# Hybrid attention block on eight cores: roots ahead of the rows' tiles, near rows loaded in pairs, a third place for key weights, some turns moved, two last products on GpSimd

## The chip, the cores and the metric

The kernel runs on the 8 cores of one Trainium2 chip, each with its own share of the rows and no traffic between cores. The metric is the device time of one launch in microseconds, which is that of the slowest core. Each core has TensorE (PE, with its weight loads PEld), VectorE (DVE), ScalarE (ACT), GpSimd (POOL) and SyncE (SP), which here only asks for transfers.

## The reference

One layer of a streaming encoder with 1024 positions, width 2048, all in float32: an RMS norm, one combined projection, three groups of attention heads, a gate, an output projection with the residual, and a last RMS norm.

```python
hn = rms_norm(h, g_norm[layer])
proj = hn @ w_in[layer]
(aq, ak, av, bq, bk, bv, iq, ik, iw, cq, gate) = jnp.split(proj, split_points, axis=-1)
oa = sliding_window_sink_attention(aq, ak, av, sinks[layer], rel_bias)     # 16 heads of 64, chunks c-2..c
ob = indexed_sparse_attention(bq, bk, bv, iq, ik, iw, rel_bias)            # 4 heads of 128, the 256 best keys by an index score
mk, mv = jnp.split(rms_norm(mem, g_mem[layer]) @ w_mem_kv[layer], [C_WIDTH], axis=-1)
oc = memory_cross_attention(cq, mk, mv)                                    # 4 heads of 128, 256 memory rows
y = jnp.concatenate([oa, ob, oc], axis=-1) * jax.nn.silu(gate)
h = h + y @ w_out[layer]
return rms_norm(h, g_final)
```

(The calls are shortened: the heads' shapes are left out.)

## The kernel before

Each core owns two chunks of 64 rows (128 rows, "own rows") and needs 256 "near rows" ahead of them for the sliding window; its sparse attention looks at all 1024 rows. Float32 products are made from two parts: a tile x is split into x_hi (ScalarE, a copy rounded to fp32r) and x_lo = x - x_hi (VectorE, for some weight tiles GpSimd), and TensorE adds hi·hi, lo·hi and hi·lo (`three`, lines 1486 to 1493).

The order of the work is a list written out by `plan()`. Every engine walks through the same list, and semaphores tie them together:

- **Q, 16 entries**: projections of own and near rows: index queries, keys and values of the window, and the sparse queries bq. Each entry takes a weight tile of 514 KB and 192 KB of turned rows (own and near together, `xw_raw`, 4 places). SP asks for both. ScalarE squares the rows (`xw_square`), VectorE adds the squares (`wsq_add`).
- **After Q**: the sums of squares give `wms`; ScalarE takes the root, VectorE refines its inverse (`inverse_root`) and makes `rs`; ScalarE scales bq, the index queries and weights (L871 to L874); TensorE turns bq (`turn`, L1506) into a bank; VectorE copies it to `bqT` (L1259). Only then can q 0 run.
- **IK, 16 entries, with q and S between**: all 1024 rows come as 16 tiles of 512 KB into `x_raw` (3 places, asked for 3 entries ahead). Each is split (`x_high`, `x_low`), squared and added (`x_square`, `x_add`), and gives the index keys. q k multiplies bqT with a tile of key weights of 256 KB (`wk_raw`, 2 places: tile k waits until q k-2 is done); S k multiplies the result with the rows' tile k.
- **O, 56 entries, in groups between q and S**: own rows against aq, both halves of the gate, and cq. Meanwhile VectorE finds the 256th largest score bit by bit (`choose`, 32 rounds, each a count over 1024 values into `count_junk`).
- **Turns**: at O 52 the window's keys are turned (`KZ_AT`), at O 54 the window's queries (`AQ_AT`), one entry into MK cq (`CQ_AT`, into bank 6, where the first turned probabilities also go).
- **MK and MV, 16 each**: keys and values of the memory, with the window attention beside it (logits, exponentials, turn, values, gate, turn for each pair of heads).
- **T, U and V**: output products (T), with cross attention and the sparse softmax beside the first of them; chosen rows against the probabilities (U); their values (V).
- **End**: output columns 0 to 1023 are complete four T entries before the last. `residual` adds the rows, VectorE multiplies the first 1024 columns with the last norm's gain (L1464), ScalarE sums squares, and the root scales all columns before four stores.

Weight tiles come into `w_raw` (5 places) and are split into `w_hi` and `w_lo` (4 places). A tile is split when the walk reaches the entry after the last use of the place that it takes. An engine's instructions run in its own order, so a split stands behind whatever that engine has ahead of it at that entry. Likewise SP asks in its own order: a wait for one place holds up all later requests. 

Of the kernel before, what the change touches and what calls it, by code (L numbers as in the profile page):

```python
# [111 lines left out]
NRAW, NW, NX, NXW, NRING, NMT = 5, 4, 3, 4, 12, 4  # L112
# [84 lines left out]
KZ_AT, AQ_AT = AT["O", 52], AT["O", 54]  # L197
# [8 lines left out]
CONSTS = 96  # L206
# [25 lines left out]
BQ_AT, IQ_AT, OWN_SCALED_AT = AT["q", 0], AT["IK", 3], AT["IK", 0]  # L232
BQ_COPY_AT, IQ_COPY_AT = AT["IK", 1], AT["IK", 2]
# [173 lines left out]
def hybrid_layer(nc, xT, xwT, x_rows, x_own, memT, mem_rows, gains, w_stream, sinks, rel_bias, one_hot, picks_in, free_in, g_final,  # L407
# [3 lines left out]
    with ctx:  # L411
# [82 lines left out]
        count_junk = at("count_junk", [P, SEQ], BF16, B + 8 * KB)  # L494
        sq_junk = at("sq_junk", [P, PIECE], BF16, B + 10 * KB)
# [93 lines left out]
        def _(sp):  # L589
            def tile(t):  # L590
# [1431 lines left out]
```

## Time and profile before

| | |
|---|---|
| runs | 460.68 us median of 3 (459.46 to 465.94) |
| profiled execution | 461.01 us, span of its slowest core 459.2 us |
| spans of the cores | 449.3, 453.7, 454.1, 447.9, 446.7, 452.3, 453.6, 459.2 us |
| busy on core 7 | PE 416.5, DVE 332.4, ACT 284.4, POOL 88.9 us |
| granted TensorE clock, mean of the cores | 0.973 to 0.984 |

All rows of this document are from core 7, the slowest. A row of the timeline gives start, duration, engine, source line and operation, then in brackets how long the engine had been idle before it and what ended that. The idle time in brackets is what a reader should look at: the same work waits either for another engine or for a transfer.

### The profile page before, as it was taken

What the parts mean: (1) busy time and instruction counts of PE and PEld (TensorE: products, weight loads), DVE (VectorE), ACT (ScalarE), POOL (GpSimd) and SP (SyncE); (2) the same over time, 40 slices, a digit from 0 to 9 for tenths busy, and PEclk for the clock granted to TensorE, in tenths of its full rate; (3) what the DMA queues carried; (4) which work ended last, traced back from release to release, by engine and by line L of the source; (5) the groups of instructions that cost most, each with busy time, mean ns of one, the idle gap of its engine ahead of it and who ended that gap; (6) DMA issues with size and microseconds to landing.
All of it is one profiled execution on the core that took longest, in us unless ns stands there. A gap on an engine that the chain in (4) does not pass through costs nothing. (4 is left out here: it accounts for less than half of the span.)

```text
span 459.2 us, 7013 instructions; the slowest of 8 cores (446.7 to 459.2 us)
## 1 busy us (share of the span) xinstructions
PE 416.5 (91%) x2536; PEld 360.2 (78%) x2536; DVE 332.4 (72%) x656; ACT 284.4 (62%) x439; POOL 88.9 (19%) x44
## 2 busy tenths in 40 slices
PE   5999668998969989998988799999997999999992
PEld 5798547996757878886876598998886899999971
DVE  3899898956438978999879878755787854443484
ACT  6797888845217576586579586654678744333363
POOL 0000000000006868876763000004000000000000
PEclk8899979999998999999999999999998999999998
DMA  8999467859786998889888994562675899633942
GB/s 212 301 308 304 144 213 228 261 138 238 148 268 158 290 324 295 269 244 304 239 299 221 264 390 160 169 190 95 211 247 190 233 297 375 190 136 96 360 142 91
DMA packets 39492, 106.07 MB, mean 231 GB/s; under 512 B 5090, under 2 KB 14578, under 8 KB 39458
## 3 DMA queue, kind: packets, MB, share of 16 engines
q1 hardware_dynamic: 38258, 102.92, 72.9%
q10 hardware_dynamic: 1200, 2.70, 2.5%
q8 instruction: 20, 0.33, 0.3%
q14 instruction: 14, 0.11, 0.1%
HBM read 103.85 MB, written 3.39 MB: 234 GB/s over the span
## 5 line engine op out<-in xcount | busy, mean ns | idle before, releaser
L793 ACT ACTIVATE w_hi<-w_raw 128x1024 fp32r<-128x1024 f32 (+1 forms) x136 | 143.2, 1058 | 100.8 <-PE bank L1492 57.3
L1112 DVE TENSOR_TENSOR w_lo<-w_raw,w_hi 128x1024 fp32r<-128x1024 f32 (+1 forms) x104 | 135.3, 1305 | 81.0 <-ACT w_hi L793 80.8
L732 POOL TENSOR_TENSOR w_lo<-w_raw,w_hi 128x1024 fp32r<-128x1024 f32 x32 | 76.9, 2420 | 161.9 <-DVE w_lo L1112 151.9
L1488 PE MATMUL bank<-w_hi,own_hi 128*128 128x512 f32 (+1 forms) x160 | 54.7, 391 | 8.7 <-DVE w_lo L1112 4.9
L1492 PE MATMUL bank<-w_hi,own_lo 128*128 128x512 f32 (+1 forms) x160 | 52.6, 377 | 0.0
L1490 PE MATMUL bank<-w_lo,own_hi 128*128 128x512 f32 (+1 forms) x160 | 52.5, 377 | 0.0
L1488 PEld LDWEIGHTS bank<-w_hi,own_hi 128*128 128x128 f32 x160 | 29.6, 193 | 18.5 <-issue 5.9
L1488 PE MATMUL bank<-q_hi,hn_hi 128*128 128x256 f32 (+2 forms) x128 | 40.5, 316 | 0.0
L1165 DVE TENSOR_SCALAR_CACHE_REDUCE count_junk<-W,cand 128x1024 bf16<-128x1024 f32 x31 | 39.5, 1273 | 0.5
L1490 PE MATMUL bank<-q_lo,hn_hi 128*128 128x256 f32 (+2 forms) x128 | 38.6, 301 | 0.0
L1492 PE MATMUL bank<-q_hi,hn_lo 128*128 128x256 f32 (+2 forms) x128 | 38.5, 301 | 0.0
L1488 PE MATMUL bank<-PTB_hi,w_hi 128*128 128x256 f32 (+1 forms) x128 | 38.0, 297 | 0.0
L1490 PE MATMUL bank<-PTB_lo,w_hi 128*128 128x256 f32 (+1 forms) x128 | 38.0, 297 | 0.0
L1492 PE MATMUL bank<-PTB_hi,w_lo 128*128 128x256 f32 (+1 forms) x128 | 37.8, 295 | 0.0
L1490 PEld LDWEIGHTS bank<-w_lo,own_hi 128*128 128x128 f32 x160 | 30.8, 193 | 5.7
L1492 PEld LDWEIGHTS bank<-w_hi,own_lo 128*128 128x128 f32 x160 | 30.8, 193 | 5.6
L1488 PE MATMUL bank<-w_hi,yT_hi 128*128 128x512 f32 x64 | 27.4, 428 | 1.8 <-DVE w_lo L1112 1.5
L1488 PEld LDWEIGHTS bank<-q_hi,hn_hi 128*128 128x128 f32 x128 | 25.0, 196 | 1.3 <-DVE q_lo L1203 0.5
L1490 PEld LDWEIGHTS bank<-q_lo,hn_hi 128*128 128x128 f32 x128 | 25.0, 195 | 1.3 <-issue 0.5
L1492 PE MATMUL bank<-w_hi,yT_lo 128*128 128x512 f32 x64 | 25.5, 399 | 0.0
L1492 PEld LDWEIGHTS bank<-q_hi,hn_lo 128*128 128x128 f32 x128 | 24.9, 195 | 0.7
L1490 PE MATMUL bank<-w_lo,yT_hi 128*128 128x512 f32 x64 | 25.4, 397 | 0.0
(262 smaller groups left out, 903.5 us busy)
## 6 DMA issues: line engine op xcount, KB each, us to landing
w_raw<-w_stream SPq DMA_DIRECT2D x105, 512.0 KB, 6.0
w_raw<-w_stream SPq DMA_DIRECT2D x16, 514.0 KB, 8.2
x_raw<-x_turned SPq DMA_DIRECT2D x16, 512.0 KB, 5.0
w_raw<-x_rows SPq DMA_DIRECT2D x16, 512.0 KB, 6.4
wk_raw<-w_stream SPq DMA_DIRECT2D x16, 256.0 KB, 5.6
xw_raw<-x_near_turned SPq DMA_DIRECT2D x16, 192.0 KB, 7.0
xn_raw<-mem_rows ACTq DMA_DIRECT2D x4, 512.0 KB, 8.0
memT_raw<-mem_turned SPq DMA_DIRECT2D x16, 128.0 KB, 7.3
```

Of the source, the lines that this page charges most:

```text
L732: pool.tensor_tensor(w_lo[:, ring_of(t), 0:w], raw_of(t, 0, w), w_hi[:, ring_of(t), 0:w].bitcast(F32), ALU.subtract)\
L793: act.activation(w_hi[:, ring_of(t), 0:w], raw_of(t, 0, w), ACT.Copy).then_inc(s.w_high, 1)
L1112: dve.tensor_tensor(dst, raw, hi.bitcast(F32), ALU.subtract).then_inc(s.w_low_dve, 1)
L1165: dve.tensor_scalar(count_junk[:, :], W[:, :], now.bitcast(F32), 0.0, ALU.is_ge, ALU.add, accum_out=count).then_inc(s.narrowed, 1)
L1488: pe.matmul(d, hi, r, start=start, stop=False)
L1490: pe.matmul(d, hi, r, start=False, stop=False)
L1492: last = pe.matmul(d, lo, r, start=False, stop=stop)
```

## The change

1. *Roots first.* After Q, VectorE makes `wms` and the inverse roots right behind the first row tile's low part; ScalarE takes the root between the high part and the square of the second tile, and scales bq, index queries and weights ahead of the third tile. bq is turned at IK 1 (`BQ_AT`) rather than q 0.
2. *Near rows in pairs.* Two k tiles in one transfer of 384 KB, 8 rather than 16 transfers, 6 places rather than 4.
3. *Constants.* Seven small loads (table, one-hot matrix, sinks, masks) go from SP's queue, where they stood between Q 2 and Q 4, to GpSimd's, ahead of all its work, with a semaphore of their own.
4. *Third place for key weights*, used by q 11 and q 14. The scratch outputs `count_junk` and `sq_junk` become 8-bit to make room.
5. *Turns.* `KZ_AT` and `AQ_AT` one entry earlier; cq is turned into bank 7, and its wait goes from the first turn of probabilities to the first product with values, two entries later.
6. *Sparse softmax.* The exponentials of the second pair of heads come one entry after those of the first.
7. *Last norm.* The products L1464 go to GpSimd.

```diff
-NRAW, NW, NX, NXW, NRING, NMT = 5, 4, 3, 4, 12, 4
+NRAW, NW, NX, NXW, NRING, NMT = 5, 4, 3, 6, 12, 4
+WK_PLACE = [k % 2 if k < 9 else (1, 0, 2)[(k - 9) % 3] for k in range(KT)]
-KZ_AT, AQ_AT = AT["O", 52], AT["O", 54]
+KZ_AT, AQ_AT = AT["O", 51], AT["O", 53]
-B_EXP_AT, B_SUM_AT = B_S_AT[1] + 2, B_S_AT[1] + 4
+B_EXP_AT, B_SUM_AT = [B_S_AT[1] + 2, B_S_AT[1] + 3], B_S_AT[1] + 4
-BQ_AT, IQ_AT, OWN_SCALED_AT = AT["q", 0], AT["IK", 3], AT["IK", 0]
+BQ_AT, IQ_AT, IQ_COPY_AT = AT["IK", 1], AT["IK", 3], AT["IK", 2]
-        count_junk = at("count_junk", [P, SEQ], BF16, B + 8 * KB)
-        sq_junk = at("sq_junk", [P, PIECE], BF16, B + 10 * KB)
+        count_junk = at("count_junk", [P, SEQ], U8, B + 8 * KB)
+        wk_third = at("wk_third", [P, 512], F32, B + 10 * KB)
+        sq_junk = at("sq_junk", [P, PIECE], U8, B + 9 * KB)
@@ SP
-                    if k >= 2:
-                        sp.wait_ge(s.w_used, AT["q", k - 2] + 1)
-                    sp.dma_start(wk_raw[:, k % 2, :], src).then_inc(sem, 16)
+                    if WK_PLACE[k] in WK_PLACE[:k]:
+                        gone = max(j for j in range(k) if WK_PLACE[j] == WK_PLACE[k])
+                        sp.wait_ge(s.w_used, AT["q", gone] + 1)
+                    elif WK_PLACE[k] == 2:
+                        sp.wait_ge(s.idx_added, IH)
+                    sp.dma_start(wk(k), src).then_inc(sem, 16)
-            def xw_tile(k):
+            def xw_tiles(pair):
+                k, place = 2 * pair, 2 * pair % NXW
                 if k >= NXW:
-                    sp.wait_ge(s.xw_low, 2 * (k - NXW) + 2)
-                    sp.wait_ge(s.wsq_done, k - NXW + 1)
-                sp.dma_start(xw_raw[:, k % NXW, :], xwT[k]).then_inc(s.xw_loaded[k % NXW], 16)
+                    sp.wait_ge(s.xw_low, 2 * (k - NXW) + 4)
+                    sp.wait_ge(s.wsq_done, k - NXW + 2)
+                sp.dma_start(xw_raw[:, place:place + 2, :].rearrange("p a b -> p (a b)"), xwT[pair]).then_inc(s.xw_loaded[place // 2], 16)
-                if kind == "Q":
-                    xw_tile(i)
+                if kind == "Q" and i % 2 == 0:
+                    xw_tiles(i // 2)
...
@@ GpSimd
+            pool.dma_start(rel_s[:, :], rel_bias).then_inc(s.table_loaded, 16)
+            pool.dma_start(one_hot_s[:, :], one_hot).then_inc(s.table_loaded, 16)
+            pool.dma_start(sink[:, :], sinks.to_broadcast([P, AH])).then_inc(s.core_loaded, 16)
...
+            pool.wait_ge(s.gf_loaded, 32)
+            for c in range(EARLY):
+                a, z = FINAL[c][0:2]
+                pool.wait_ge(s.h_ready, c + 1)
+                pool.tensor_tensor(out_s[:, a:z], h_res[:, a:z], gf_b[:, a:z], ALU.mult).then_inc(s.hg_ready, 1)
@@ TensorE
-                    turn(bank[6], [cq[:, P * b:P * b + P] for b in range(4)], s.cq_turned)
+                    turn(bank[7], [cq[:, P * b:P * b + P] for b in range(4)], s.cq_turned)
...
                         if j == 0:
-                            pe.wait_ge(s.own_evac, 4)
+                            pe.wait_ge(s.cqT_ready, 1)
...
                         if j == 0:
-                            pe.wait_ge(s.cqT_ready, 1)
+                            pe.wait_ge(s.aqT_low, 2)
```

VectorE's order after Q, before. `hn_lo` is a row tile's low part (tiles 0 to 3 here), `xsq_sum` adds its squares, `wms` to `rs` are the roots, `bqT` copies the turned queries, `akv` scales the window's keys and values:

```order
L1096 SCALAR_TENSOR_TENSOR hn_lo<-x_raw,gT,hn_hi 128x1024 x2
L1103 TENSOR_TENSOR xsq_sum<-xsq_sum,xsq 128x1024
L1096 SCALAR_TENSOR_TENSOR hn_lo<-x_raw,gT,hn_hi 128x1024
L1103 TENSOR_TENSOR xsq_sum<-xsq_sum,xsq 128x1024
L1252 TENSOR_SCALAR wms<-bank 128x3
L1138 RECIPROCAL wrstd<-wrms 128x3
```

Some rows of the refinement later, still before:

```order
L1255 TENSOR_SCALAR rs<-wrstd 128x1 x4
L1096 SCALAR_TENSOR_TENSOR hn_lo<-x_raw,gT,hn_hi 128x1024
L1103 TENSOR_TENSOR xsq_sum<-xsq_sum,xsq 128x1024
L1259 COPY bqT<-bank 128x512
L1261 TENSOR_SCALAR akv<-bank,wrstd 128x256 x3
```

The same place now, from the refinement's last row on:

```order
L1155 SCALAR_TENSOR_TENSOR wrstd<-wfix,wrstd 128x3
L1265 TENSOR_SCALAR rs<-wrstd 128x1 x4
L1111 SCALAR_TENSOR_TENSOR hn_lo<-x_raw,gT,hn_hi 128x1024
L1269 COPY bqT<-bank 128x512
L1271 TENSOR_SCALAR akv<-bank,wrstd 128x256 x3
L1118 TENSOR_TENSOR xsq_sum<-xsq_sum,xsq 128x1024
L1111 SCALAR_TENSOR_TENSOR hn_lo<-x_raw,gT,hn_hi 128x1024
L1118 TENSOR_TENSOR xsq_sum<-xsq_sum,xsq 128x1024
L1111 SCALAR_TENSOR_TENSOR hn_lo<-x_raw,gT,hn_hi 128x1024
```

Behind tile 0's low part now come the roots; tile 1's low part, then bqT and akv, and only then tiles 2 and 3 with their sums. All the same instructions are there; none is gone.

ScalarE's order at the sparse softmax, before. `SB` are the exponentials, `w_hi` a weight tile's high part, `PT` a copy of turned probabilities, `yT_hi` a turned output:

```order
L1004 ACTIVATE PT<-bank 128x512
L1032 ACTIVATE SB,dcand<-SB,bn 128x128
L1032 ACTIVATE SB,dcand<-SB,bn 128x640
L1032 ACTIVATE SB,dnv<-SB,nv 128x128 x3
L1032 ACTIVATE SB,dcand<-SB,bn 128x128
L1032 ACTIVATE SB,dcand<-SB,bn 128x640
L1032 ACTIVATE SB,dnv<-SB,nv 128x128 x3
L793 ACTIVATE w_hi<-w_raw 128x1024
L820 ACTIVATE yT_hi<-bank 128x128 x2
L793 ACTIVATE w_hi<-w_raw 128x1024 x2
```

And now:

```order
L1019 ACTIVATE PT<-bank 128x512
L1047 ACTIVATE SB,dcand<-SB,bn 128x128
L1047 ACTIVATE SB,dcand<-SB,bn 128x640
L1047 ACTIVATE SB,dnv<-SB,nv 128x128 x3
L808 ACTIVATE w_hi<-w_raw 128x1024
L835 ACTIVATE yT_hi<-bank 128x128 x2
L1047 ACTIVATE SB,dcand<-SB,bn 128x128
L1047 ACTIVATE SB,dcand<-SB,bn 128x640
L1047 ACTIVATE SB,dnv<-SB,nv 128x128 x3
L808 ACTIVATE w_hi<-w_raw 128x1024 x2
```

One weight tile's high part and the two yT_hi moved from behind the ten exponentials to between the two fives.

## Rows read from the trace of the kernel before

**Rows 1.** The page: busy us and share of the span.
```profile
PE 416.5 (91%) x2536; PEld 360.2 (78%) x2536; DVE 332.4 (72%) x656; ACT 284.4 (62%) x439; POOL 88.9 (19%) x44
```
**Rows 2.** Timeline of PE from bq's turn on: start, us, instruction, [idle before].
```profile
60.85 1.11 PE L1506 MATMUL bank<-ident,bq 128*128 128x128 f32 x4 [5.13 <-ACT bq L871]
62.84 2.04 PE L1561 MATMUL bank<-bqT,wk_raw 128*128 128x128 f32 x8 [0.88 <-DVE bqT L1259]
70.18 1.16 PE L1561 MATMUL bank<-bqT,wk_raw 128*128 128x128 f32 x8 [1.46 <-DMA wk_raw<-w_stream]
76.92 1.16 PE L1561 MATMUL bank<-bqT,wk_raw 128*128 128x128 f32 x8 [0.51 <-DMA wk_raw<-w_stream]
```
**Rows 3.** Timeline of DVE in the same stretch: low parts of tiles 0, 3, 4 and the mean square.
```profile
51.20 1.28 DVE L1096 SCALAR_TENSOR_TENSOR hn_lo<-x_raw,gT,hn_hi 128x1024 fp32r<-128x1024 f32 x1 [1.33 <-ACT hn_hi L777]
...
57.85 0.15 DVE L1252 TENSOR_SCALAR wms<-bank 128x3 f32<-128x3 f32 x1
59.34 1.28 DVE L1096 SCALAR_TENSOR_TENSOR hn_lo<-x_raw,gT,hn_hi 128x1024 fp32r<-128x1024 f32 x1
63.79 1.28 DVE L1096 SCALAR_TENSOR_TENSOR hn_lo<-x_raw,gT,hn_hi 128x1024 fp32r<-128x1024 f32 x1
```
**Rows 4.** Timeline of SP's queue: requests for key weights 0, 1 and 2.
```profile
54.88 0.42 SPq L601 DMA_DIRECT2D wk_raw<-w_stream  x1
65.49 0.43 SPq L601 DMA_DIRECT2D wk_raw<-w_stream  x1
70.75 0.43 SPq L601 DMA_DIRECT2D wk_raw<-w_stream  x1
```
**Rows 5.** Timeline of PE: the first projection, and the bias table's products.
```profile
9.15 0.56 PE L1488 MATMUL bank<-w_hi,own_hi 128*128 128x260 f32 x1 [3.63 <-DVE w_lo L1112]
20.68 1.90 PE L1686 MATMUL bank<-one_hot_s,rel_s 32*32 32x512 f32 x4
```
**Rows 6.** Stretches: PE, PEld, DVE, ACT, POOL busy, then clock, DMA share, GB/s.
```profile
0.00:10.00 10.00, 4.85 (x24) 4.69 (x25) 2.63 (x5) 5.60 (x10) 0.85 (x7) 0.91 0.83 209
10.00:30.00 20.00, 19.96 (x113) 16.88 (x113) 16.68 (x29) 17.02 (x33) 0.00 (x0) 0.88 0.99 296
```
**Rows 7.** Timeline of PE: key weights of q 9.
```profile
136.99 1.35 PE L1561 MATMUL bank<-bqT,wk_raw 128*128 128x128 f32 x8 [3.75 <-DMA wk_raw<-w_stream]
```
**Rows 8.** Timeline of PE: queries' turn, first logits, first turn of probabilities.
```profile
249.43 1.09 PE L1506 MATMUL bank<-ident,aq 128*128 128x128 f32 x8 [1.70 <-DVE kz_lo L1318]
254.71 0.35 PE L1488 MATMUL bank<-kz_hi,aqT_hi 128*128 128x256 f32 x1 [1.38 <-DVE side_lo L1326]
262.96 0.63 PE L1506 MATMUL bank<-ident,SA 128*128 128x128 f32 x4 [1.82 <-DVE cqT L1331]
```
**Rows 9.** Timeline of ACT in the same stretch.
```profile
259.50 1.06 ACT L793 ACTIVATE w_hi<-w_raw 128x1024 fp32r<-128x1024 f32 x1 [1.88 <-DMA w_raw<-w_stream]
261.36 0.49 ACT L1010 ACTIVATE SA<-SA,neg 128x257 f32<-128x257 f32 x1
```
**Rows 10.** Timeline of PE at the sparse softmax, then of ACT.
```profile
346.43 0.66 PE L1506 MATMUL bank<-ident,SB 128*128 128x128 f32 x4 [0.90 <-ACT SB L1032]
348.64 0.51 PE L1488 MATMUL bank<-w_hi,yT_hi 128*128 128x512 f32 x1 [1.54 <-DVE w_lo L1112]
346.29 1.04 ACT L793 ACTIVATE w_hi<-w_raw 128x1024 fp32r<-128x1024 f32 x1
```
**Rows 11.** Timeline of DVE and ACT at the end.
```profile
449.15 0.69 DVE L1464 TENSOR_TENSOR out_s<-h_res,gf_b 128x512 f32<-128x512 f32 x1
449.76 1.35 DVE L1228 TENSOR_TENSOR h_res<-bank,h_res 128x512 f32<-128x512 f32 x3
450.48 0.63 ACT L825 ACTIVATE fin_junk<-h_res 128x512 bf16<-128x512 f32 x1 [0.68 <-DVE h_res L1228]
```
**Rows 12.** Groups of instructions by line: busy us, mean ns, idle before.
```profile
L732 POOL TENSOR_TENSOR w_lo<-w_raw,w_hi 128x1024 fp32r<-128x1024 f32 x32 | 76.9, 2420 | 161.9 <-DVE w_lo L1112 151.9 <-ACT w_hi L793 9.9
L1203 DVE TENSOR_TENSOR q_lo<-bank,q_hi 128x512 fp32r<-128x512 f32 x16 | 11.0, 685 | 11.9 <-ACT q_hi L814 11.9
```

More of the change, by code:

```diff
@@ L11 @@
 I32 = mybir.dt.int32
+U8 = mybir.dt.uint8
 ALU = mybir.AluOpType
@@ L205 @@
 NARROWED = STEP_DONE[-1]
-CONSTS = 96
+CONSTS = 80
 BIAS_AT = AT["MV", 13]
@@ L390, in __init__ @@
         self.w_loaded = [sem(f"w_loaded{i}") for i in range(NRAW)]
-        self.n_loaded = [sem(f"n_loaded{i}") for i in range(2)]
+        self.n_loaded = [sem(f"n_loaded{i}") for i in range(3)]
         self.x_loaded = [sem(f"x_loaded{i}") for i in range(NX)]
-        self.xw_loaded = [sem(f"xw_loaded{i}") for i in range(NXW)]
+        self.xw_loaded = [sem(f"xw_loaded{i}") for i in range(NXW // 2)]
         self.memT_loaded = [sem(f"memT_loaded{i}") for i in range(NMT)]
@@ L858, in _ @@
                     x_high(k)
+                    if n == AT["Q", KT - 1]:
+                        act.wait_ge(s.wms_done, 1)
+                        act.activation(wrms[:, :], wms[:, :], ACT.Sqrt).then_inc(s.wrt_done, 1)
                     x_square(k)
                 if n == AT["Q", KT - 1]:
-                    x_high(2)
-                    x_square(2)
-                    act.wait_ge(s.wms_done, 1)
-                    act.activation(wrms[:, :], wms[:, :], ACT.Sqrt).then_inc(s.wrt_done, 1)
-                if kind == "IK" and i + X_LEAD < KT:
-                    x_high(i + X_LEAD)
-                    x_square(i + X_LEAD)
-                if n == OWN_SCALED_AT:
                     act.wait_ge(s.wrstd_ready, 2)
@@ L874, in _ @@
                     act.activation(iw[:, :], bank[0][:, IH * CHUNK:IQW], ACT.Copy, scale=rs[:, 1:2]).then_inc(s.iq_ready, 1)
+                    x_high(2)
+                    x_square(2)
+                if kind == "IK" and i + X_LEAD < KT:
+                    x_high(i + X_LEAD)
+                    x_square(i + X_LEAD)
                 if n == IQ_COPY_AT:
@@ L1024, in _ @@
                         act.activation(mv[:, t, :], bank[2 + t], ACT.Copy, scale=mrstd[:, t:t + 1]).then_inc(s.mv_ready, 1)
-                if n == B_EXP_AT:
-                    act.wait_ge(s.b_pick, 4)
-                    for hp in range(2):
+                for hp in range(2):
+                    if n == B_EXP_AT[hp]:
+                        act.wait_ge(s.b_pick, 4)
                         for g, (a, z) in enumerate(GROUPS):
@@ L1262, in _ @@
                     last.then_inc(s.akv_ready, 1)
+                    x_add(1)
+                    x_low(2)
+                    x_add(2)
                 if n == SCORE_AT[0] - 1:
@@ L1330, in _ @@
                     dve.wait_ge(s.cq_turned, 1)
-                    dve.tensor_copy(cqT[:, :, :].rearrange("p a b -> p (a b)"), bank[6]).then_inc(s.cqT_ready, 1)
+                    dve.tensor_copy(cqT[:, :, :].rearrange("p a b -> p (a b)"), bank[7]).then_inc(s.cqT_ready, 1)
                 for j in range(PAIRS):
@@ L1560, in turn_queries @@
                 for h in range(BH):
-                    last = pe.matmul(dst[:, :, h, :], wk_raw[:, k % 2, P * h:P * h + P], bqT[:, h, :], start=True, stop=True)
+                    last = pe.matmul(dst[:, :, h, :], wk(k)[:, P * h:P * h + P], bqT[:, h, :], start=True, stop=True)
                 return last
@@ L1961, in build_program @@
     xT = given("x_turned", (KT, P, SEQ))
-    xwT = given("x_near_turned", (KT, P, 384))
+    xwT = given("x_near_turned", (KT // 2, P, 768))
     x_rows = given("x_rows", (X_TILES, P, 1024))
@@ L2011 @@
                         "x_turned": np.ascontiguousarray(keys.reshape(SEQ, D).T.reshape(KT, P, SEQ)),
-                        "x_near_turned": np.ascontiguousarray(near.T.reshape(KT, P, 384)),
+                        "x_near_turned": np.ascontiguousarray(near.T.reshape(KT // 2, 2, P, 384).transpose(0, 2, 1, 3).reshape(KT // 2, P, 768)),
                         "x_rows": np.ascontiguousarray(np.stack(rows)),
```

45 lines of the change are left out of this document (16 added, 29 removed).

## The prediction

> **What bounds the kernel now.** I read the page first: PE is busy 416.5 of 459.2 us [rows 1], so the end can move only by what PE stands idle (42.7 us), by time at a lower granted clock, or by work off PE behind its last product. I then went through PE's timeline for the larger idle times. The reader is to see that they are few and that each names another cause: 3.63 us before the first projection [rows 5]; 5.13 and 0.88 us around the turn of bq, then 1.46 and 0.51 us for key weights 1 and 2 [rows 2]; 3.75 us for key weights 9 [rows 7]; 1.70, 1.38 and 1.82 us around the window's turns [rows 8]; 0.90 and 1.54 us at the sparse softmax [rows 10]. Behind the last product lies a tail on VectorE and ScalarE [rows 11]. For each I asked what the engine or queue named would be waiting for if this wait were gone.
>
> **Roots first.** The hole of 5.13 us is there because `wms` is made at 57.85, behind the low parts of tiles 1 and 2 and two sums; it takes 59.34 - 57.85 = 1.49 us from there to the end of the roots [rows 3]. Now `wms` comes right behind tile 0's low part, which starts at 51.20 and takes 1.28, so at 52.5. ScalarE's root then stands behind tile 1's high part, which ended about 0.7 us later; the inverse roots are ready at about 54.6, 4.8 us earlier than before, and bq is turned at 55.4 instead of 60.85. Its copy is done at 56.6, IK 1 runs until about 57.7, and q 0 could start there instead of at 62.84: 5.1 us earlier on paper.
>
> Three things stand behind it. First, SP asks for key weights 0 behind row tile 4, and tile 4 waits until tile 1's low part has given up its place. That low part now comes behind the roots, so the request moves from 54.88 [rows 4] to about 56.1. Requests 1 and 2 in this stretch took 70.18 - 65.49 = 4.7 us and 76.92 - 70.75 = 6.2 us until PE had them [rows 2, 4], so q 0 starts at 60.8 to 62.3; I take 61.5. Second, VectorE does all the same work. From 51.20 to tile 4's low part at 63.79 [rows 3] it held 11.5 us of work and some 1.1 us of waits; now it waits for the root (0.7) and for the turn (0.3). So tile 4 starts 0.1 us earlier at best. Third, the request for key weights 1 stands behind row tile 7, which waits for that low part: it goes out at 65.4 as before, and q 1 starts at 70.1 instead of 70.18. PE thus gives back at q 1 and q 2 what it gained at q 0: from q 2 on (76.92) PE has no idle time above 0.25 us until the index scores, so q 2 is where a gain would have to arrive. Term: **-0.1**; from -5.1 (the key weights land early each time) to +0.5 (tiles 5 and 6, now asked for 3.3 and 1.9 us later, land late).
>
> **Near rows in pairs, constants.** The stage moves 16 x 706 KB, and the transfers' share is 0.99 of 10 to 30 us at 296 GB/s [rows 6]. The bytes stay the same. Fewer and larger rows of a transfer and two more places help little where the engines are full anyway. Against it, weight tile 0 now stands behind 384 instead of 192 KB: 197 KB at 209 GB/s [rows 6] is 0.9 us on the first projection (9.15 [rows 5]), and the one-hot matrix of 224 KB, from its new queue, may come ahead of it for up to another 1.1. Cores that start late mostly catch up. Term: **0**, from -1.0 (the larger lead) to +2.0. The seven requests leave SP's queue, but the transfers were full through that hole, so this gives nothing.
>
> **Third place for key weights.** q 9 keeps its place number and its position in SP's order, so the 3.75 us of [rows 7] are untouched. From q 11 on two q's are five or more O tiles apart, and SP runs at most five tiles ahead, so the place was free when asked for. Term: **0** (-0.5 to 0). Shorter scratch outputs: the counts of VectorE go by their 1024 inputs, so 0 as well.
>
> **Turns.** Keys to queries stays two O tiles apart: ScalarE and VectorE come to the keys' copies behind the same work, so the 1.70 us stay. Queries to logits are now three O tiles apart, not two; one tile is 1.4 us of PE, and the wait of 1.38 [rows 8] goes. The wait of 1.82 us at the first turn of probabilities was for cq's copy; now the turn needs only the exponentials, whose last one ended at 261.36 + 0.49, about 262.0 with its sum, against 262.96 [rows 8, 9]. They stand behind a weight tile that landed at 259.50 [rows 9], and that tile is asked for when the low part of a tile of O 54 is done, which comes about 1.4 us later now, since copies of keys go ahead of it. So on this core the two gains don't add: PE arrives 1.4 us earlier and waits for ScalarE until 262.3 or so. Term: **-0.7**; from -2.3 (1.38 + 0.95) to +0.3.
>
> **Sparse softmax.** PE waits at 346.43 for the exponentials and then until 348.64 for a weight tile whose high part stood behind them, at 346.29 [rows 10]. Now that high part (1.04) and two small copies go ahead of the second five: the turn moves to about 347.7, and with its 0.66 us the tile's products start at 348.4 without the second wait. Term: **-0.2**; down to -1.7 if the shorter second pause also spares the lower clock that follows it, up to +0.4.
>
> **Last norm.** VectorE's second product at 449.15 (0.69) pushes `h_res` to 449.76, where half of the last product was ready about 0.3 us earlier; ScalarE's squares follow at 450.48 [rows 11]. GpSimd takes about 1.2 us for each product (2420 ns for 1024 columns [rows 12]) and has some 4 us until the scaling. Term: **-0.3**. The other end: the products stand in VectorE's way. VectorE's subtractions from a bank took 685 ns on average, in GpSimd's stretch and out of it [rows 12], so I take no loss; the bound is one product of GpSimd, +1.2.
>
> **Sum.** -0.1 + 0 + 0 - 0.7 - 0.2 - 0.3 = -1.3 us against the profiled execution's 461.0 us (span 459.2 and 1.8 around it): 459.7. That execution is 0.3 us above the median of the runs, so **459.4 us** for a median, -0.3%.
>
> **Rivals.**
> *The roots pay in full.* If key weights 0 to 2 land as PE wants them, q 0's 5.1 us reach q 2: 459.4 - 5.0 = 454.4. For it: waits for these weights are only 1.46 and 0.51 us [rows 2], so a small change of the traffic removes them. Against it: VectorE's chain to tile 4 keeps its length.
> *Slower: the first tiles come late.* The first projection starts 2.0 us later (both prices above), PE's pause before it grows from 3.63 to 5.6 us, and the granted clock, 0.91 and 0.88 in the first two stretches [rows 6] where PE had paused, stays at its lower level (1.2 of 2.4 GHz) longer; the loss now is 10 x 0.09 + 20 x 0.12 = 3.3 us, half as much again is 1.7. It gives 459.4 + 2.0 + 1.7 = 463.1. It decides if the first projection starts after 10.5 us and bq's roots end as much later.
> *The tables from GpSimd come late.* The bias table's products run at 20.68 [rows 5], in PE's own order, so all behind them would stand. If GpSimd could issue only while VectorE is idle (3.3 of 20 us [rows 6]), seven requests of about 0.8 us would take until some 30 us beyond 4, and PE would stand about 12 us: 471. The Trainium skill (SBUF — State Buffer, SBUF: two separate sides) warns of this: descriptors for transfers from GpSimd's queue are blocked while VectorE runs a fast two-port operation. By that rule it would need such operations here, and none runs in this stretch that I can see; no run shows it.
> *Nothing moves.* All terms fall to other waits: 460.7.
>
> **How the numbers follow.** Forecast (458 to 460.3) 0.45, roots in full 0.20, late first tiles 0.17, nothing moves 0.13, tables late 0.03, other 0.02. The range 455.0 to 462.2 takes in the forecast, nothing, most of the full payment and the milder half of the late start. 2% is 9.2 us, about what a measurement of this kernel can tell from no change; no case but the tables reaches it upward, and downward only several full payments together: faster 0.03, same 0.93, slower 0.04.
>
> **What would show it.** Right: bq's turn near 55.4 us, q 0 near 61.5 waiting for its key weights, q 1 near 70; no wait for `side_lo`; the turn of probabilities waiting for ScalarE instead of `cqT`; one wait instead of two at the sparse softmax; squares a little earlier. Wrong: q 0 before 59 us, q 2 before 74, a first projection after 10.5, or the bias table's products waiting for a transfer.

## The result, and the profile after

| | median us | range | runs |
|---|---|---|---|
| before, beside it | 461.19 | 459.46 to 465.94 | 4 |
| changed | 472.38 | 468.40 to 474.56 | 4 |

The ratio is 1.0216 (95%: 1.0113 to 1.032). I had said 459.4 us, and 455.0 to 462.2 as the range: the result lies 10 us outside. The profiled execution took 473.08 us; its slowest core is core 2, with a span of 471.3 us.

Busy time of each engine on that page, then its row of the granted TensorE clock in forty slices (tenths of full speed):

```profile
PE 432.9 (92%) x2536; PEld 375.3 (80%) x2536; DVE 333.4 (71%) x654; ACT 285.2 (61%) x439; POOL 95.4 (20%) x53
PEclk8888877888778888999999989999999999999997
```

PE is busy for 16.4 us more than in [rows 1] with the same products, and the clock row reads 8 and 7 over its first 16 slices. The same row of the kernel before:

```profile
PEclk8899979999998999999999999999998999999998
```

Cores of the changed kernel, span and mean granted clock:

```profile
core 0: 469.1 us, clock 0.910
...
core 2: 471.3 us, clock 0.913
...
core 4: 460.1 us, clock 0.915
```

All eight cores are at 0.910 to 0.917; before they were at 0.973 to 0.984. Stretches of core 2 of the changed kernel (PE, PEld, DVE, ACT, POOL busy, granted clock, DMA share, GB/s):

```profile
10.00:27.00 17.00, 17.00 (x96) 14.35 (x96) 13.43 (x23) 13.88 (x25) 1.93 (x4) 0.86 0.97 310
27.00:60.00 33.00, 29.76 (x171) 25.49 (x169) 27.69 (x55) 29.18 (x52) 0.24 (x1) 0.81 0.73 227
80.00:127.00 47.00, 46.08 (x260) 40.18 (x259) 27.75 (x28) 22.39 (x26) 0.00 (x0) 0.81 0.67 179
131.00:186.00 55.00, 55.00 (x269) 47.58 (x268) 42.47 (x98) 30.32 (x37) 30.65 (x14) 0.81 0.85 259
187.00:270.00 83.00, 73.72 (x391) 60.54 (x390) 71.77 (x163) 55.09 (x75) 50.06 (x22) 1.00 0.87 253
```

And of core 7 of the kernel before, the same stretches:

```profile
27.00:60.00 33.00, 26.42 (x168) 22.44 (x167) 28.62 (x52) 28.51 (x48) 0.00 (x0) 0.99 0.80 252
80.00:127.00 47.00, 45.23 (x281) 38.12 (x280) 30.25 (x37) 24.23 (x29) 0.00 (x0) 1.00 0.79 198
131.00:186.00 55.00, 49.01 (x258) 41.21 (x257) 42.76 (x111) 32.00 (x38) 37.91 (x17) 0.97 0.86 260
187.00:270.00 83.00, 75.25 (x418) 62.57 (x417) 73.71 (x168) 56.97 (x84) 42.81 (x19) 1.00 0.93 274
```

A granted clock of 0.81 is neither of TensorE's two levels: it lies between 1.2 and 2.4 GHz. It holds on core 2 from 27 to 186 us, with dips to 0.50 inside, and then ends; on cores 4 and 5 it runs from 47 to 206 us. The Trainium skill (TensorE: Matmul & The Clock Gate, Part 1) describes such a level: a peak-current limit that takes a whole die to 13/16 of the clock. 13/16 is 0.8125, and the trace agrees with the level; the runs below show neighbouring pairs of cores, not dies.

So there are two questions: is this stretch the change's doing, and what does the change do where it is absent. Since a time is that of the slowest core, one core with the stretch sets it. All executions are therefore read core by core here, with two measures:

- *Slowed pairs.* The stretch always took both of cores 0/1, 2/3, 4/5 or 6/7. A pair counts as slowed when both mean clocks are below 0.945. Nothing lies near that line: nine in ten slowed cores read 0.90 to 0.93 and the tenth 0.80 to 0.88, all other cores 0.957 to 0.992. In the changed kernel's four executions 11 of 16 pairs are slowed. Where a table gives the mean span of slowed cores, it takes those above 0.895 alone.
- *Undisturbed cores.* For each core position the mean span over the executions in which its pair was not slowed, less the same of the kernel before on the same chip, averaged over the positions. One core's span scatters by 3.6 us, from which the 95% intervals are made. (The ratios of the tables below compare the executions near the fastest of each kernel, nearly all without a slowed pair, and are missing where too few were left; the 1.0216 above has slowed pairs in all four executions of the changed kernel.)

PE's timeline on core 2 of the changed kernel, at the places that the prediction speaks of:

```profile
259.76 1.09 PE L1514 MATMUL bank<-ident,aq 128*128 128x128 f32 x8 [1.37 <-DVE kz_lo L1331]
270.31 0.87 PE L1514 MATMUL bank<-ident,cq 128*128 128x128 f32 x4 [2.40 <-ACT cq L952]
```

Of [rows 8] the first wait stays, the one for `side_lo` is gone, and the one for `cqT` has become one of the turn of cq for ScalarE's cq. bq, q 0 and q 1 follow under the experiments, on cores at full clock.

### The profile page after: what moved, and what is told of

Its sections match the earlier page's. It is cut to its first block and busy times, and to the rows that moved or that the text cites. A ratio compares the mean times of both kernels' runs of the same rounds, so it can differ in the third digit from the quotient of the medians.

```text
span 471.3 us, 6997 instructions; the slowest of 8 cores (460.1 to 471.3 us)
## 1 busy us (share of the span) xinstructions
PE 432.9 (92%) x2536; PEld 375.3 (80%) x2536; DVE 333.4 (71%) x654; ACT 285.2 (61%) x439; POOL 95.4 (20%) x53
## 5 line engine op out<-in xcount | busy, mean ns | idle before, releaser
L1500 PE MATMUL bank<-w_hi,own_lo 128*128 128x512 f32 (+1 forms) x160 | 54.6, 391 | 0.0
L1498 PE MATMUL bank<-w_lo,own_hi 128*128 128x512 f32 (+1 forms) x160 | 54.6, 391 | 0.0
L1180 DVE TENSOR_SCALAR_CACHE_REDUCE count_junk<-W,cand 128x1024 uint8<-128x1024 f32 x31 | 39.5, 1274 | 0.5
L1500 PEld LDWEIGHTS bank<-w_hi,own_lo 128*128 128x128 f32 x160 | 32.9, 206 | 5.7
L1498 PEld LDWEIGHTS bank<-w_lo,own_hi 128*128 128x128 f32 x160 | 32.9, 206 | 5.6
L1496 PEld LDWEIGHTS bank<-q_hi,hn_hi 128*128 128x128 f32 x128 | 27.2, 213 | 1.4 <-DVE q_lo L1218 0.3
L1498 PEld LDWEIGHTS bank<-q_lo,hn_hi 128*128 128x128 f32 x128 | 27.1, 212 | 1.4 <-issue 0.6
L1569 PEld LDWEIGHTS bank<-bqT,wk_raw 128*128 128x128 f32 x112 | 18.7, 240 | 11.7 <-DMA wk_raw<-w_stream 9.2
L765 POOL TENSOR_TENSOR out_s<-h_res,gf_b 128x512 f32<-128x512 f32 x2 | 2.6, 1301 | 125.6 <-DVE h_res L1243 125.6
L1500 PEld LDWEIGHTS bank<-q_hi,hn_lo 128*128 128x128 f32 x128 | 27.1, 212 | 0.8
```

What stands on the lines that cost most here:

```text
L765: pool.tensor_tensor(out_s[:, a:z], h_res[:, a:z], gf_b[:, a:z], ALU.mult).then_inc(s.hg_ready, 1)
L1180: dve.tensor_scalar(count_junk[:, :], W[:, :], now.bitcast(F32), 0.0, ALU.is_ge, ALU.add, accum_out=count).then_inc(s.narrowed, 1)
L1496: pe.matmul(d, hi, r, start=start, stop=False)
L1498: pe.matmul(d, hi, r, start=False, stop=False)
L1500: last = pe.matmul(d, lo, r, start=False, stop=stop)
L1569: last = pe.matmul(dst[:, :, h, :], wk(k)[:, P * h:P * h + P], bqT[:, h, :], start=True, stop=True)
```

## Experiments

### One part at a time

Each kernel is the kernel before with one part of the change. *Roots* (e1):

```diff
-BQ_AT, IQ_AT, OWN_SCALED_AT = AT["q", 0], AT["IK", 3], AT["IK", 0]
+BQ_AT, IQ_AT, IQ_COPY_AT = AT["IK", 1], AT["IK", 3], AT["IK", 2]
```

(with the moved lines on ScalarE and VectorE)

> Only the roots are put ahead of tiles 1 and 2 (with bq's turn at IK 1). Theory C (the loss is a stretch of granted clock 0.81 that the first stage's new transfers bring on): no such stretch, mean clocks 0.97 to 0.98 on all cores, time 458 to 461 us. Rival R (the roots' new order is what brings the stretch, as PE's rest of 5 us is gone): cores at 0.91, 468 to 473 us. Rival L (a matter of the chip and the moment, whatever the kernel): some cores at 0.91 in this kernel and in the kernel before alike.

*Pairs* (e2):

```diff
-NRAW, NW, NX, NXW, NRING, NMT = 5, 4, 3, 4, 12, 4
+NRAW, NW, NX, NXW, NRING, NMT = 5, 4, 3, 6, 12, 4
```

(with `xw_tiles` and the paired array)

> Only the near rows come in pairs, in six places; the constants stay on SP's queue (they count on a semaphore of their own). Theory C: if the pairs alone bring the stretch at 0.81, cores at 0.91 and 468 to 473 us; if not, 459 to 462 us. Rival R: no stretch, 460 to 462 us. Rival L: as in the kernel before of the same runs.

*Constants* (e3), and the *late parts* (e4): third place, turns, sparse softmax, last norm.

```diff
-                    sp.dma_start(rel_s[:, :], rel_bias).then_inc(s.table_loaded, 16)
+            pool.dma_start(rel_s[:, :], rel_bias).then_inc(s.table_loaded, 16)
```

> Only the seven requests for tables and constants go from SP's to GpSimd's queue. Theory C: if these bring the stretch at 0.81, cores at 0.91 and 468 to 473 us; if not, 459 to 462 us. Rival R: 460 to 462 us. Rival L: as in the kernel before of the same runs.

> Only the parts behind the first stage: third place for key weights, turns, sparse softmax, last norm, shorter scratch outputs. All theories but L: no stretch at 0.81, since the kernel is the same up to 90 us; my terms give -1.2 us against the kernel before: 459 to 460 us. Rival L: as in the kernel before of the same runs.

Measured on one chip (A; before: 463.24 us, 13 of 124 pairs slowed):

| | median us | ratio, 95% | slowed pairs | undisturbed cores, us |
|---|---|---|---|---|
| e1 roots | 462.36 | 1.0025 (0.9967 to 1.0082) | 2 of 40 | +0.7 ± 1.0 |
| e2 pairs | 464.15 | 1.0016 (0.9959 to 1.0072) | 4 of 40 | -0.1 ± 1.0 |
| e3 constants | 461.67 | 1.0002 (0.9955 to 1.005) | 3 of 40 | +0.5 ± 1.0 |
| e4 late parts | 461.16 | 0.9984 (0.9931 to 1.0037) | 3 of 40 | -1.7 ± 1.0 |

No part alone makes 11 us. And the kernel before has the stretch too: in 13 of its 31 executions here one pair was slowed, those cores' spans averaging 465.0 us where the others' are 454.9. So theories C and R fall in the form in which one part brings the stretch on in half of the pairs, and L gains.

### The whole change, and the change less one part

> The changed kernel once more. With the parts run one by one, 12 of 160 core pairs (0/1, 2/3, 4/5, 6/7) had mean clocks near 0.91, and 13 of 124 in the kernel before; in the four runs of the changed kernel it was 10 of 16. Theory J (two parts of the first stage together bring on the stretch at 0.81, none alone does): again half of the pairs or more near 0.91, time 468 to 474 us. Rival L (that chip and that moment): some 10 in 100 of the pairs, 459 to 462 us where no pair is slowed.

e6 puts the roots back, e7 the single near rows, e8 the constants.

> The changed kernel with the roots, and bq's turn, where they were before. Theory J: if the roots are one of the two parts, pairs near 0.91 fall back to some 10 in 100 and the time to 459 to 462 us; if pairs and constants suffice, it stays at half of the pairs or more. Rival L: as e5, 10 in 100.

> The changed kernel with near rows one by one in four places (and, to have the semaphores for it, without the third place for key weights and the shorter scratch outputs). Theory J: if the pairs are one of the two parts, back to 10 in 100 of the core pairs near 0.91 and 459 to 462 us. Rival L: as e5, 10 in 100.

> The changed kernel with the seven requests for tables and constants back on SP's queue. Theory J: if they are one of the two parts, back to 10 in 100 of the core pairs near 0.91 and 459 to 462 us. Rival L: as e5, 10 in 100.

Another chip (B):

| | median us | slowed pairs |
|---|---|---|
| before | 474.20 | 11 of 28 |
| e5 changed | 471.84 | 11 of 16 |
| e6 less roots | 467.26 | 11 of 24 |
| e7 less pairs and third place | 470.13 | 6 of 16 |
| e8 less constants | 469.62 | 11 of 24 |

On this chip the kernel before is as far from 461 us as the changed one, in one execution at 486.72 us with clocks down to 0.82. That is Rival L for the size of the loss. Whether the change raises the frequency, so few executions can't tell: on chip B every execution but one of the kernel before has a slowed pair, whatever the kernel. (The expectation speaks of 10 of 16 pairs in the first four executions; it is 11.)

### Requests ahead, less load, and both kernels again

e9 puts two requests ahead of row tiles:

```diff
+WK_ASK = {AT["IK", 1]: 0, AT["IK", 3]: 1}
...
+                if n in WK_ASK:
+                    tile(TILE[AT["q", WK_ASK[n]]])
                 if kind == "IK" and 0 < i < KT - X_LEAD:
                     x_tile(i + X_LEAD)
```

> The changed kernel, with the requests for key weights 0 and 1 put ahead of those for row tiles 4 and 6 on SP's queue. On cores whose clock isn't slowed, the roots' gain stood in q 0's and q 1's waits for these weights (2.5 to 3.8 and 4.0 to 5.2 us). Theory W (the request's place in the queue is what takes the gain): q 0 starts near 57 and q 1 near 66 us without a wait above 1 us, the index scores start near 103 instead of 107.5 us, and undisturbed cores end 4 us earlier than those of the changed kernel. Rival V (VectorE's chain of low parts is as late anyway): PE waits as long for the low part of a row tile instead, the index scores start at 106.5 to 107.5, ends within 1 us.

> The changed kernel with the roots where they were, again. Theory H (roots first without earlier requests is a loss, by two waits and two stretches at half the clock in place of one): undisturbed cores end 1.5 to 3 us earlier than those of the changed kernel and 2 to 3 us earlier than those of the kernel before. My prediction's sum: equal to the changed kernel within 0.2 us, 1.2 us below the kernel before.

> The changed kernel again, beside the kernel before on one chip. Rival L (the slowed clock is a matter of chip and moment): core pairs near 0.91 are as frequent as in the kernel before (within what so few runs can tell), and undisturbed cores end -2 to +0.5 us against the kernel before. Theory J (the change brings it on): at least twice as frequent as in the kernel before.

e12 leaves products out, those of the rows' low parts with the weights' high parts in the first stage (`lo` of `three` is the rows' low part here). Its expectation below names the weights' low parts instead, but their products stay; a third of the stage's products is gone either way.

```diff
-                    three([bank[b][:, 0:z - a]], *own, [hi], [lo], start, stop)
+                    two([bank[b][:, 0:z - a]], *own, [hi], [lo], start, stop)
```

> The changed kernel with the third of each three products of the first stage left out (rows times low parts of weights), so that PE has a third less to do there. Theory P (PE's load in the first 28 us brings on the stretch at 0.81): no core's stretch starts at 27 to 28 us, core pairs near 0.91 are rarer or start after 50 us. Rival M (chip and moment, whatever PE does): the stretch starts at 27 to 28 us as before and is as frequent as in the other three.

Chip C:

| | median us | slowed pairs | undisturbed cores, us | mean span of slowed cores, clock above 0.895 |
|---|---|---|---|---|
| before | 459.74 | 8 of 76 | | 462.4 |
| e9 requests ahead | 466.58 | 8 of 28 | -2.2 ± 1.3 | 464.5 |
| e10 less roots | 463.67 | 11 of 36 | -2.5 ± 1.2 | 460.8 |
| e11 changed | 470.50 | 9 of 24 | -0.9 ± 1.5 | 467.1 |
| e12 less load | 456.74 | 0 of 48 | -0.9 ± 0.9 | |

The ratio of e10 to the kernel before is 0.9927 (0.9869 to 0.9986), that of e12 0.9972 (0.9943 to 1.0001).

*The load.* Stretch 10 to 27 us, and the one after it, on core 0 of e12:

```profile
10.00:27.00 17.00, 13.84 (x62) 10.80 (x63) 13.33 (x23) 13.38 (x25) 2.00 (x4) 0.80 1.00 321
27.00:60.00 33.00, 22.53 (x128) 17.64 (x127) 30.72 (x58) 31.98 (x54) 0.17 (x1) 0.91 0.75 240
```

PE is busy 13.84 of 17 us instead of 17.00, and no pair was slowed in 12 executions, where the other three kernels of this family had 28 of 88 (15 of their 22 executions). So PE's load in the first stage matters (Theory P); that there is no stretch without it, 12 executions can't show, as the changed kernel had 12 without one on chip E. The missing products also gain no time that shows, -0.9 ± 0.9 us against -0.9 ± 1.5 in e11: the transfers' share is 1.00 in that stretch. The load doesn't choose the core: in one execution of e11, core 0 and core 2 have the same load ahead of 27 us. Core 0, then core 2:

```profile
10.00:27.00 17.00, 16.86 (x91) 14.29 (x92) 13.78 (x24) 13.63 (x26) 2.09 (x4) 0.84 0.98 323
...
80.00:127.00 47.00, 44.89 (x285) 38.06 (x283) 30.06 (x36) 23.93 (x28) 0.00 (x0) 1.00 0.71 186
```

```profile
10.00:27.00 17.00, 17.00 (x95) 14.41 (x95) 13.56 (x23) 13.37 (x25) 1.10 (x2) 0.86 0.98 322
...
80.00:127.00 47.00, 46.08 (x259) 40.20 (x258) 27.34 (x28) 22.37 (x26) 0.00 (x0) 0.81 0.67 181
```

*The roots.* Here the two orders can be laid side by side. PE on core 0 of e10 (roots where they were), with granted clocks by stretch behind it:

```profile
59.09 1.12 PE L1517 MATMUL bank<-ident,bq 128*128 128x128 f32 x4 [5.14 <-ACT bq L887]
61.09 2.05 PE L1572 MATMUL bank<-bqT,wk_raw 128*128 128x128 f32 x8 [0.88 <-DVE bqT L1275]
68.12 1.16 PE L1572 MATMUL bank<-bqT,wk_raw 128*128 128x128 f32 x8 [0.86 <-DMA wk_raw<-w_stream]
69.03 0.48 PE L1499 MATMUL bank<-q_hi,hn_hi 128*128 128x512 f32 x1
...
74.15 1.05 PE L1572 MATMUL bank<-bqT,wk_raw 128*128 128x128 f32 x8
...
104.43 1.95 PE L1728 MATMUL bank<-ikT,iqT 128*128 128x512 f32 x4 [0.88 <-DVE ikT L1281]
```

```profile
62.00:66.00 4.00, 4.00 (x18) 3.38 (x17) 4.00 (x5) 2.83 (x4) 0.00 (x0) 0.63 0.29 74
66.00:70.00 4.00, 3.14 (x19) 2.45 (x18) 4.00 (x5) 4.00 (x5) 0.00 (x0) 1.00 0.73 268
70.00:74.00 4.00, 4.00 (x29) 3.67 (x29) 4.00 (x5) 3.39 (x5) 0.00 (x0) 1.00 0.82 257
```

PE on core 6 of e11 (roots first), and its stretches:

```profile
53.57 0.66 PE L1514 MATMUL bank<-ident,bq 128*128 128x128 f32 x4 [1.36 <-ACT bq L881]
...
58.34 1.16 PE L1569 MATMUL bank<-bqT,wk_raw 128*128 128x128 f32 x8 [3.11 <-DMA wk_raw<-w_stream]
...
68.73 2.07 PE L1569 MATMUL bank<-bqT,wk_raw 128*128 128x128 f32 x8 [4.36 <-DMA wk_raw<-w_stream]
70.46 0.77 PE L1496 MATMUL bank<-q_hi,hn_hi 128*128 128x512 f32 x1
...
77.11 1.05 PE L1569 MATMUL bank<-bqT,wk_raw 128*128 128x128 f32 x8
```

```profile
66.00:70.00 4.00, 1.27 (x6) 1.27 (x7) 4.00 (x5) 2.47 (x3) 0.00 (x0) 0.63 0.58 214
70.00:74.00 4.00, 4.00 (x18) 3.71 (x18) 3.94 (x5) 2.75 (x4) 0.00 (x0) 0.52 0.83 226
```

SP's request for key weights 1 on the same two cores, e10 and then e11:

```profile
63.74 0.43 SPq L612 DMA_DIRECT2D wk_raw<-w_stream  x1
```

```profile
63.73 0.44 SPq L611 DMA_DIRECT2D wk_raw<-w_stream  x1
```

The requests went out as forecast: key weights 0, 1, 2 at 53.11, 63.74, 69.00 us in e10 and at 54.39, 63.73, 68.79 us in e11. q 0 starts 2.75 us earlier (58.34, not 61.09), then PE stands 4.36 us for key weights 1, and the granted clock falls to half right when the dense first logits begin: their first product takes 0.77 instead of 0.48 us. q 2 starts at 77.11 instead of 74.15. Of these 2.96 us, 0.61 are q 1's later start, 0.82 q 1 itself (70.46 - 68.73 against 69.03 - 68.12) and 1.53 the logits (from 70.46 to 75.27 against 69.03 to 72.31). In e10 the half clock lies over the copy's wait, q 0 and row products (0.52 from 58 to 62 us).

These are two cores of two executions. The mean start of q 2 and of the first index score over all undisturbed cores of the profiled executions says the same on every chip:

| | q 2, roots first | q 2, roots as before | scores, roots first | scores, roots as before |
|---|---|---|---|---|
| A (e1; e2, e3, e4) | 78.4 | 76.2 | 108.6 | 106.6 |
| B (e5; e6) | 78.4 | 74.5 | 108.6 | 104.6 |
| C (e11; e10) | 77.1 | 74.3 | 107.4 | 104.4 |
| E (e17; e18) | 76.5 | 73.9 | 106.5 | 104.1 |

Theory H holds: on chips B and C the changed kernel's undisturbed cores end 1.8 ± 1.4 us after those without the roots. On slowed cores it is 6.3 us on chip C (467.1 against 460.8) and 3.7 on chip B (465.0 against 461.3), each with some 2.4 us to either side.

*The requests.* PE on core 0 of e9:

```profile
54.60 1.11 PE L1517 MATMUL bank<-ident,bq 128*128 128x128 f32 x4 [1.36 <-ACT bq L884]
...
57.22 1.40 PE L1572 MATMUL bank<-bqT,wk_raw 128*128 128x128 f32 x8
60.00 0.74 PE L1553 MATMUL bank<-hn_hi,ikw 128*128 128x512 f32 x2 [1.38 <-DVE hn_lo L1114]
...
64.67 1.15 PE L1553 MATMUL bank<-hn_hi,ikw 128*128 128x512 f32 x2 [1.14 <-DVE hn_lo L1114]
...
66.50 1.94 PE L1572 MATMUL bank<-bqT,wk_raw 128*128 128x128 f32 x8
...
75.91 1.16 PE L1572 MATMUL bank<-bqT,wk_raw 128*128 128x128 f32 x8 [2.43 <-DMA wk_raw<-w_stream]
```

q 0 and q 1 start without a wait, as Theory W had it. But PE then waits for low parts of row tiles (1.38, 0.70, 1.14 us) and 2.43 us for key weights 2; the index scores start at 106.31 us, and the eight cores' median is 106.0, against 104.4 on the undisturbed cores of e10. That is Rival V. e9 is level with e10 (+0.3 ± 1.5 us): the roots' gain comes back only to nothing.

### The new transfers, and the late parts

e13 has only pairs and constants; e14 the old first stage, roots first with requests ahead, and the late parts; e15 and e18 are e4 again, e16 is e2 again, e17 is the changed kernel again.

> Only the near rows in pairs and the constants on GpSimd's queue. Theory G (together they take PE's gaps out of 12 to 27 us, and with them the slowed stretch comes more often): at least twice as many core pairs near 0.91 as in the kernel before of the same runs, 25 in 100 or more. Rival L (chip and moment alone): the same share as before. Undisturbed cores: -1 to +0.5 us by either.

> The first stage's transfers as before; roots first, with the requests for key weights 0 and 1 ahead of row tiles 4 and 6; and the late parts. Theory G: the slowed stretch as rare as in the kernel before; undisturbed cores end 2 to 4 us below it (1.7 of the late parts, 0.5 to 2 of the roots). Rival: more frequent, if a dense second stage brings it on as well.

> The late parts alone, again. Theory G: the slowed stretch as rare as in the kernel before, undisturbed cores 1 to 2.5 us below it (it was 1.7 us, give or take 1). Rival: the 1.7 us were chance, and it is nothing.

> The near rows in pairs alone, again. If gaps in PE's first stage are what counts, the pairs alone (no gap left from 17 to 22 us on all eight cores) make the slowed stretch more frequent than before, though it was 4 of 40 against 13 of 124 in the first runs; if those runs tell the truth, it is again as rare as before and the constants' queue is what is needed.

Chip D:

| | median us | ratio, 95% | slowed pairs | undisturbed cores, us |
|---|---|---|---|---|
| before | 460.30 | | 16 of 140 | |
| e13 pairs, constants | 457.40 | 0.995 (0.9909 to 0.9992) | 8 of 48 | -0.7 ± 0.9 |
| e14 roots, requests ahead, late | 461.88 | 1.0006 (0.9959 to 1.0053) | 6 of 48 | -1.6 ± 0.9 |
| e15 late parts | 455.92 | 0.9963 (0.9918 to 1.0008) | 2 of 48 | -2.0 ± 0.9 |
| e16 pairs | 459.85 | 1.0021 (0.9975 to 1.0067) | 4 of 48 | +1.3 ± 0.9 |

Theory G wanted 25 in 100 for e13; it is 17, against 11 of the kernel before: not shown. (On chip C all three kernels with pairs and constants were slowed more, 28 of 88 pairs against 8 of 76, or 15 of 22 executions against 7 of 19; here it is 5 of 12 against 12 of 35.) Pairs alone (e16) are once more slowed as rarely as the kernel before, and e15 repeats e4's gain. e14 adds nothing to it (+0.4 ± 1.1 us against e15): the roots don't pay with their requests moved and the old first stage either.

> The changed kernel a last time. Theory J (the change as a whole makes the slowed stretch more frequent): at least twice the share of core pairs near 0.91 of the kernel before in the same runs, and a median 3 to 10 us above it. Rival L (chip and moment alone): the same share within a factor of 1.5, and a median within 2 us. Undisturbed cores by both: -2 to +1 us.

> The late parts alone a last time: if they are a version that beats both, undisturbed cores 1 to 3 us below the kernel before, no more slowed pairs than it, and a median 1 to 4 us below it and below the changed kernel.

Chip E, where the stretch hardly occurs:

| | median us | ratio, 95% | slowed pairs | undisturbed cores, us |
|---|---|---|---|---|
| before | 457.56 | | 1 of 92 | |
| e17 changed | 456.37 | 0.9991 (0.9955 to 1.0026) | 0 of 48 | +0.2 ± 0.9 |
| e18 late parts | 455.19 | 0.9951 (0.9911 to 0.9991) | 2 of 48 | -1.9 ± 0.9 |

Here the changed kernel is level with the one before: the 11 us are gone, with not a line of it altered. Over chips B, C and E together its undisturbed cores differ by -0.1 ± 0.7 us. The late parts alone, over A, D and E, give -1.9 ± 0.5 us: of all versions theirs is the best supported gain on the kernel before, 0.4%, and on E they beat the changed kernel too (the ratio's interval lies below 1 on E and reaches 1.0008 on D; on A it is 0.9984 with an interval around 1). The changed kernel less the roots (e6, e10) is at least level with them, with -2.8 ± 2.2 us on B and -2.5 ± 1.2 on C, but was slowed in 22 of 60 pairs there; the two were never run side by side.

## Why the prediction was wrong, and where it was right

**The step that failed** is the first sentence on the sum: that it can be made against one profiled execution, whose clocks of 0.973 to 0.984 I took as given. My only clock rival was a longer time at 1.2 GHz at the start. No rival held a third level for 159 us, from which a core loses 10 to 17 us (on C: 462.4 against 451.5 us before, 467.1 against 450.6 changed), and no term said that the time of eight cores is that of any slowed pair. The kernel before has it in 49 of 460 pairs on five chips, and in 39 of 115 executions at least one. The 11 us are: in four executions of the changed kernel 11 of 16 pairs slowed, and in the profiled one of the kernel before none (of its other three only the times are on record). So the sum had the wrong thing to add to: its -1.3 us was set against an execution without the stretch, and the range had no term for one.

**Does the change bring it on?** That stays open. On B and C the changed kernel had 20 of 40 pairs slowed, the kernel before 19 of 104; on E 0 of 48 and 1 of 92. By executions with at least one such pair it is 4 of 4 against 6 of 7 on B, 5 of 6 against 7 of 19 on C, and 0 of 12 against 1 of 23 on E. The pairs of one execution are not independent, no single part nor e13 shows it clearly, and only the load is shown to matter (e12). Nor are chip and moment told apart, as each chip was measured in one session. That the roots make the stretch dearer where it occurs is likely on C (6.3 us against 1.6 on undisturbed cores) and not shown on B (3.7 against 2.4).

**Roots, -0.1.** The steps up to q 1 held: bq's turn at 53 to 56 us (I had 55.4), q 0 at 57.4 to 61.0 waiting for its weights (61.5), q 1 at 67 to 71 waiting again (about 70), the requests within 0.2 us of their old times from key weights 1 on. (That q 0 came before 59 us, which I had named as a sign of being wrong, says little: on B, C and E the old order too has bq's turn at 58.6 to 59.0 on average, not 60.85.) What failed is the step that PE gives back at q 1 and q 2 just what it gained at q 0. It gives back more: the second wait grew from at most 1.5 us to between 3 and 5 on most cores, and the half clock behind it, which the term put at nothing, now falls on the logits. q 2 comes 2.2 to 3.9 us later, not 0.1 earlier. In the time the term measured +1.8 ± 1.4 us (B and C), +0.7 ± 1.0 alone on A, and in changed against late parts on E, with pairs and constants in it, +2.0 ± 1.0. So the roots cost some 1 to 2 us; that this lies beyond my +0.5 is likely, not certain. The rival that the roots pay in full fell with e9: even with the weights there, VectorE's low parts stop PE.

**Pairs and constants, 0.** Together -0.7 ± 0.9 (e13); pairs alone -0.1 ± 1.0 (e2) and +1.3 ± 0.9 (e16), constants alone +0.5 ± 1.0 (e3): no gain or loss that repeats, and all within -1.0 to +2.0. The first projection on e17's core 4 starts at 9.56 us, the bias table's products at 20.74 against 20.68 [rows 5]: neither the late first tiles nor the late tables came. The Trainium skill's rule on GpSimd's descriptors (SBUF — State Buffer, SBUF: two separate sides) would have shown as a late table; no run here shows it. (Each request held GpSimd for 0.5 to 0.7 us; I had 0.8.)

**Third place, 0.** Nothing shows that it did anything. q 9's wait of [rows 7] is absent on cores 0, 1 and 6 of e1, which hasn't the third place, and there is one of 2.88 us on core 5 of e18, which has it: it comes and goes with the core and the execution. A count into the 8-bit `count_junk` takes 1274 ns, where it took 1273.

**Turns, sparse softmax, last norm: -1.2 together.** Measured -1.9 ± 0.5 together: the sign was right, the size too small. They were never run apart, but the traces split them. On core 4 of e18:

```profile
235.52 1.09 PE L1517 MATMUL bank<-ident,aq 128*128 128x128 f32 x8 [1.47 <-DVE kz_lo L1334]
332.01 0.65 PE L1517 MATMUL bank<-ident,SB 128*128 128x128 f32 x4 [2.18 <-ACT SB L1048]
```

The wait for `kz_lo` stays, a little shorter, there is none for `side_lo`, and the sparse softmax has one wait of 2.18 us instead of 0.90 + 1.54 [rows 10], 0.26 less, as forecast. One sign was wrong: I had the turn of probabilities wait for ScalarE. On most cores it has no wait or one below 0.4 us (1.11 once, core 5 of e15); the turn of cq has, on some cores (2.40 us on core 2 above) and not on others (none on e18's core 4). PE's four waits of this place (before the turn of queries, the logits, the turn of cq and that of probabilities) add up to 4.1 us on average over the cores of the kernel before and to 2.7 over those of e4, e15 and e18. So the term of the turns, -0.7, is the one too small: an estimate from these waits is -1.3. The last norm, on e17's core 4:

```profile
445.64 1.28 DVE L1243 TENSOR_TENSOR h_res<-bank,h_res 128x512 f32<-128x512 f32 x2
...
446.47 2.55 POOL L765 TENSOR_TENSOR out_s<-h_res,gf_b 128x512 f32<-128x512 f32 x2 [126.31 <-DVE h_res L1243]
...
448.22 1.45 DVE L1243 TENSOR_TENSOR h_res<-bank,h_res 128x512 f32<-128x512 f32 x3 [1.29 <-PE bank L1500]
```

GpSimd takes 1.30 us a product (I had 1.2) and VectorE now waits 1.29 us for PE instead of being late itself; from the first `h_res` to the summing of squares it is 4.85 us, where it was 5.07, and 5.05 to 5.07 on every core of six kernels with the products on VectorE. Together -1.3, -0.3 and -0.2 come within 0.1 us of the measured -1.9.

## What to carry to other kernels

Read the granted clock of every core in every execution before a cause is sought in the code: a loss with the same waits and 16 us more of busy PE is a clock, and a comparison of a few executions can differ by 2% through it alone; compare cores at equal clock on one chip, in the same session. When one long pause of PE is split into two shorter ones, ask what runs right behind the second, since the lower clock is paid by whatever work comes next. And a weight that is asked for earlier helps only as far as the next engine's chain, here VectorE's low parts, is ahead too.

## What was not expected of the hardware

- A granted clock of 0.81 for about 159 us, starting at 27 to 28 us (once, on cores 4 and 5, at 47), always on both cores of a neighbouring pair, while other pairs of the same die stay at 1.00. Against the Trainium skill's page named above, which has a whole die in that state for as long as its load lasts, the measurement decides: on core 2 of the changed kernel it ended at 186 us with PE busy 55.00 of 55 us up to there, and it did not come back from 270 to 440 us, where PE is busy 167 of 170 us at 0.99. On all 28 slowed cores of the profiled executions it starts and ends within 3 us of these times, but for the two above.
- How often it comes differs from chip to chip, or from session to session: 1 of 92 pairs of the kernel before on E, 11 of 28 on B. There single executions of it also had mean clocks of 0.80 to 0.88 and took 480 to 487 us; so had single ones of other kernels on A, B and C (484.54 to 494.73 us, the longest of the changed kernel). No trace of one was kept.
- GpSimd sends three requests at once and the rest late, although no wait in its program holds them (core 4 of e17):

```profile
2.94 0.57 POOL L731 DMA_DIRECT2D sink<-sinks  x1
12.12 0.55 POOL L732 DMA_DIRECT2D maskb<-mask_b  x1 [8.62 <-issue]
18.94 0.55 POOL L733 DMA_DIRECT2D maska<-mask_a  x1 [6.27 <-issue]
25.01 0.54 POOL L734 DMA_DIRECT2D picks<-picks  x1 [5.52 <-issue]
```

The fourth, fifth and sixth go out 0.3 to 0.4 us after the request before each has landed (at about 11.7, 18.6 and 24.7 us, from 8.8, 6.5 and 5.8 us between issue and landing). The kernel sets `dynamic_dma_scratch_size=256`; whether that is what holds them was not tested. The last goes out at 25.54 us and is read from 48.6 on, so it cost nothing here. A table that is needed at 20 us couldn't have been the fifth, which goes out at 18.94.
